# mLSTM state stage: spread falls copied by ScalarE and multiplied by GpSimd; band masks written within the job stream

## What was changed

The fall is copied from `side[0]` by ScalarE into SBUF (two free columns of HX), and the bank is free after the copy (`fallread`). GpSimd multiplies the copy with the queries. The outputs wait for the products. The three copies that fill BAND move from the start of each windowed attention to behind the epilogue of an earlier job of the same layer.

```diff
+    def fall(d):
+        return HX[:, 6 + d, :]
...
         def falls(i, d):                       # TensorE
             if (i, d) != (0, 0):
-                pe.wait_ge(*step("qa", i - (d == 0), 1 - d))
+                pe.wait_ge(*step("fallread", i - (d == 0), 1 - d))
             spread(side[0], i, d, AROW[:, 0:LAT]).then_inc(*pe.mark("ma", i, d))
...
             if h == 1:                         # scores(h)
-                pe.wait_ge(*step("qa", 3, 1))
+                pe.wait_ge(*step("fallread", 3, 1))
...
                 pe.wait_ge(*step("mixed", h - 1))   # outs(h)
+            pe.wait_ge(*step("qa", i, 1))
...
     def mlstm_act(act, A):
+
+        def falls(i, d):
+            act.wait_ge(*step("ma", i, d))
+            if i:
+                act.wait_ge(*step("qa", i - 1, d))
+            A(fall(d), side[0][:, :], AF.Copy, scale=1.0).then_inc(*act.mark("fallread", i, d))
+
+        falls(0, 0)
+        falls(0, 1)
         for i in range(4):
             for d in range(2):
                 act.wait_ge(*step("mst", i, d))
                 A(CST[:, i, state_from(d)[0], d, :], state_psum(d, 0), AF.Copy, scale=1.0).then_inc(*act.mark("state0", i, d))
             act.also("state0", i)
+            if i + 1 < 4:
+                falls(i + 1, 0)
+                falls(i + 1, 1)
...
-        def queries(i, d):                     # VectorE
-            dve.wait_ge(*step("ma", i, d))
-            TT(QA[:, i, d, :], LQ[:, i, :], side[0][:, :], ALU.mult).then_inc(*dve.mark("qa", i, d))
...
         weights(0)
-        queries(0, 0)
-        queries(0, 1)
         for i in range(4):
             if i + 1 < 4:
                 weights(i + 1)
             chain(i)
-            if i + 1 < 4:
-                queries(i + 1, 0)
-                queries(i + 1, 1)
...
+                        if j.kind == "silu" and (j.more["dst"], j.more["at"]) == ("GA", 3):
+                            dve.wait_ge(*step("hlo", f"s{j.layer}", 1, POOL_LO[-1]))
+                            V.tensor_copy(BAND[:, 0, :], IDENT).then_inc(*dve.mark())
+                            V.tensor_copy(BAND[:, 1:3, :], CONST[:, 5:7, :]).then_inc(*dve.mark())
+                            V.tensor_copy(BAND[:, 3, :], ONES).then_inc(*dve.mark("band", f"win{j.layer}"))
...
             elif p[0] == "attn":
-                if w != "even":
-
-                    V.tensor_copy(BAND[:, 0, :], IDENT).then_inc(*dve.mark())
-                    V.tensor_copy(BAND[:, 1:3, :], CONST[:, 5:7, :]).then_inc(*dve.mark())
-                    V.tensor_copy(BAND[:, 3, :], ONES).then_inc(*dve.mark("band", w))
...
+            elif p[0] == "mlstm":              # GpSimd
+                for i in range(4):
+                    for d in range(2):
+                        pool.wait_ge(*step("fallread", i, d))
+                        nc.gpsimd.tensor_tensor(QA[:, i, d, :], LQ[:, i, :], fall(d), ALU.mult).then_inc(*pool.mark("qa", i, d))
```

## The computation

```python
def step(state, inp):
    C, n, m = state
    qc, kc, vc, ic, fc = inp
    b = jnp.cumsum(fc, axis=-1)
    logw = jnp.where(lower, b[..., :, None] - b[..., None, :] + ic[..., None, :], -jnp.inf)
    log_inter = b + m[..., None]
    m_t = jnp.maximum(log_inter, jnp.max(logw, axis=-1))
    w_inter = jnp.exp(log_inter - m_t)
    s = jnp.einsum('bhtd,bhsd->bhts', qc, kc) * jnp.exp(logw - m_t[..., None])
    num = w_inter[..., None] * jnp.einsum('bhvd,bhtd->bhtv', C, qc) + jnp.einsum('bhts,bhsv->bhtv', s, vc)
    den = w_inter * jnp.einsum('bhd,bhtd->bht', n, qc) + jnp.sum(s, axis=-1)
    h = num / jnp.maximum(jnp.abs(den), jnp.exp(-m_t))[..., None]
    return mlstm_state_update(state, kc, vc, ic, b), h
```

## The kernel as it stood

| | before |
|---|---|
| median of 3 runs | 2659.6 us (2650.29 to 2662.57) |
| profiled execution, its own time | 2654.18 us |
| its span | 2652.4 us |
| mean granted TensorE clock | 0.965 |
| TensorE busy | 2459.0 us (93%) |
| VectorE busy | 1545.1 us (58%) |
| ScalarE busy | 947.9 us (36%) |
| GpSimd busy | 190.3 us (7%) |
| chain that ended last, by engine | PE 82%, DVE 9%, ACT 4%, DMA 3%, POOL 1%, issue 1% |

### One profiled run, no edit

One profiled execution on the slowest core, in us unless ns is written; L12 is line 12 of the kernel. 1 busy time (PEld: TensorE's weight loads), 2 busy tenths in 40 slices (PEclk: granted clock), 3 DMA queues, 4 the chain that ended last, 5 costly groups with the idle time before them and its releaser, 6 DMA issues.

```text
span 2652.4 us, 33704 instructions
## 1 busy us (share of the span) xinstructions
PE 2459.0 (93%) x13758; PEld 1967.3 (74%) x13758; DVE 1545.1 (58%) x2428; ACT 947.9 (36%) x1699; POOL 190.3 (7%) x149
## 2 busy tenths in 40 slices
PE   4998898989999999989998889999989989989997
PEld 2875565678888888868886767877768866858765
DVE  4256578638757576665426578878753256363464
ACT  3355556523222121234233332322344135343352
POOL 0000001002101011100000011101100000000010
PEclk8999899999999999999999999999989989999899
DMA  6233200022332332211120144454321120112301
GB/s 233 80 120 114 84 1 1 9 87 88 100 115 98 118 109 95 99 56 64 64 80 1 43 141 157 164 168 145 127 64 59 63 75 1 48 40 86 109 1 64
DMA packets 65994, 223.61 MB, mean 84 GB/s; under 512 B 7216, under 2 KB 10928, under 8 KB 65072
## 3 DMA queue, kind: packets, MB, share of 16 engines
q1 hardware_dynamic: 63648, 214.65, 24.0%
q10 hardware_dynamic: 2192, 6.82, 0.7%
HBM read 219.34 MB, written 2.10 MB: 83 GB/s over the span
## 4 chain that ended last, share of the span: by engine, by line
PE 82%; DVE 9%; ACT 4%; DMA 3%; POOL 1%; issue 1%; SPq 0%; ACTq 0%; DVEq 0%
PE pair L1084 21%; PE pair L1085 20%; PE pair L1086 20%; PE pair L1251 5%; PE side L1300 3%; PE pair L1287 2%; DMA RAW<-in_w 2%; DVE T L1950 2%; ACT T L1697 1%; PE side L1287 1%; PE pair L1110 1%; DVE ACC L1939 1%; DVE WL L1799 1%; PE pair L763 1%; PE pair L1262 1%
## 5 line engine op out<-in xcount | busy, mean ns | idle before, releaser
L1084 PE MATMUL pair<-HH,WH 128*128 128x512 f32 (+1 forms) x2496 | 887.3, 355 | 44.6 <-DVE HL L1958 36.5
L1085 PE MATMUL pair<-HL,WH 128*128 128x512 f32 (+1 forms) x2496 | 872.7, 350 | 0.0
L1086 PE MATMUL pair<-HH,WL 128*128 128x512 f32 (+1 forms) x2496 | 871.9, 349 | 0.0
L1799 DVE TENSOR_TENSOR WL<-RAW,WH 128x1024 fp32r<-128x1024 f32 (+4 forms) x286 | 314.2, 1099 | 524.3 <-ACT WH L1399 513.8
L1399 ACT CAST WH<-RAW 128x1024 fp32r<-128x1024 f32 (+4 forms) x286 | 271.4, 949 | 889.3 <-DMA RAW<-in_w 887.0
L1084 PEld LDWEIGHTS pair<-HH,WH 128*128 128x128 f32 x2496 | 478.7, 192 | 129.7 <-DVE HL L1958 48.5
L1086 PEld LDWEIGHTS pair<-HH,WL 128*128 128x128 f32 x2496 | 479.4, 192 | 59.8
L1085 PEld LDWEIGHTS pair<-HL,WH 128*128 128x128 f32 x2496 | 480.5, 192 | 58.3 <-issue 1.2
L1939 DVE SCALAR_TENSOR_TENSOR ACC<-MODW,CVF,ACC 128x512 f32<-128x512 f32 x336 | 305.5, 967 | 0.0
L1084 PE MATMUL pair<-DH,WH 128*128 128x512 f32 (+1 forms) x624 | 227.9, 365 | 11.8 <-POOL DL L2311 10.4
L1085 PE MATMUL pair<-DL,WH 128*128 128x512 f32 (+1 forms) x624 | 220.8, 354 | 0.0
(11 more groups left out here) (317 smaller groups left out, 2563.7 us busy)
## 6 DMA issues: line engine op xcount, KB each, us to landing
RAW<-in_w SPq DMA_DIRECT2D x250, 512.0 KB, 3.5
MODW<-in_w SPq DMA_DIRECT2D x96, 512.0 KB, 4.3
RAW<-in_w SPq DMA_DIRECT2D x48, 384.0 KB, 3.0
RAW<-in_w SPq DMA_DIRECT2D x16, 256.0 KB, 2.6
DFL<-in_dft_lat ACTq DMA_DIRECT2D x4, 1024.0 KB, 7.2
X<-in_x SPq DMA_DIRECT2D x1, 3072.0 KB, 15.9
out_x<-X SPq DMA_DIRECT2D x8, 256.0 KB, 2.0
RAW<-in_w SPq DMA_DIRECT2D x8, 192.0 KB, 2.4
```

The source lines that it names most:

```text
L1084: mm(out[0:j.m, c:e], wh[k], a, start=k == 0, stop=False)
L1085: mm(out[0:j.m, c:e], wh[k], b, start=False, stop=False)
L1086: ins = mm(out[0:j.m, c:e], wl[k], a, start=False, stop=k == j.k - 1)
L1799: TT(WL[:, j.n % NRING, 0:c], RAW[:, j.n % NRING, 0:c], WH[:, j.n % NRING, 0:c].bitcast(F32), ALU.subtract).then_inc(*dve.mark("lo", j.n))
```

## On the chip

Change in run time: -0.37%.

| | before | after |
|---|---|---|
| median | 2656.48 us (20 runs, 2648.95 to 2664.96) | 2648.09 us (20 runs, 2641.83 to 2652.36) |
| ratio | | 0.9963, 95% interval [0.9954, 0.9973] |
| span of the profiled execution | 2652.4 us | 2641.6 us |
| mean granted TensorE clock | 0.965 | 0.968 |
| GpSimd busy | 190.3 us | 200.6 us |

What follows compares the result with a forecast made beforehand. The prediction took TensorE (93% busy) to bound the kernel, with the change acting where it waits; 4.5 + 0.6 + 2 + 0.5, about 7.5 us or 0.3%, gave 2652 us, range 2643 to 2662.

Steps and rivals of the forecast that it cites:

- The hand-overs: mLSTM state stage: with ScalarE freeing side bank 0, states start about 1.5 us earlier in each of three hand-overs, 4.5 us.
- The first pair: mLSTM state stage, first hand-over, (0,0) to (0,1): gives about 0.6 us.
- The clock: State stage: two of four stages ran at lowered TensorE clock after idle times; shorter idle times save part, 2 us.
- GpSimd off the path: State stage: GpSimd's products cost about 1.36 us, two per pair in about 7 us; nobody needs them before the outputs.
- The bands: Second windowed attention: three band copies lie between VectorE's Y and the first matmul; moving them saves about 0.5 us.
- ScalarE's DMA issues hide the copies: Earlier windowed attention: ScalarE's DMA issues hide the three band copies there.
- the shifted idle times would bring the lower clock into the heads' stage: Heads' stage: 40 us at 1.5 times would add 20 us, ending at about 2672 us; slower had chance 0.06.

## Afterwards

### Why the prediction was right

**The cause, outright.** TensorE was late with the states of each pair of heads because PSUM bank `side[0]` was released behind VectorE's chain of state updates. Only then could TensorE write the second row of falls into the bank (the second spread, 1.08 us), and the states stood behind it. Releasing the bank ahead of the end of the chain took the state stage of the mLSTM, from its first spread to the first running maximum of the heads' stage, from 34.9 to 26.7 us, 8.2 us. The median fell by 8.4 us, from 2656.48 to 2648.09 us (ratio 0.9963, interval [0.9954, 0.9973]). With the copy kept on ScalarE but made to wait for the chain, the stage took 32.8 us; with no copy at all, but VectorE's product of the first direction put ahead of the chain, 29.1 us. So it is the time of release, not the engine, that carries most of the gain. These stage times are of one profiled execution each; the times of whole runs agree with them but are too coarse to tell 2 us apart.

**The hand-overs: 1.5 us each, 4.5 us, were forecast.** A hand-over runs from the first states matmul of one pair of heads to that of the next. At full clock one took 7.35 us before (states at 1410.39 and 1417.74) and 5.97 us after (1405.26 and 1411.23): 1.4 us each, 4.1 us for the three. The forecast said that the second spread and the chain would end together, near 1409; in the trace after, both ended at about 1405.2 to 1405.3, with a copy of 0.60 us. In the last hand-over the spread ended 0.9 us ahead of the states, which waited for the chain alone.

**The first pair: 0.6 us forecast.** Ahead of its states the bank passes from the first direction's spread to the second's. The states began 5.33 us after the first spread before (1394.02 - 1388.69) and 4.58 us after it now (1393.37 - 1388.79): 0.75 us.

**The clock: 2 us forecast, 3.3 us found.** This term was sized too small. Two stretches of states ran partly at 1.2 GHz (granted 0.66 and 0.75); after the change all ran at 1.00. What is left of the 8.2 us beside 4.1 and 0.75 is 3.3 us, and with VectorE's product still releasing the bank behind the chain, but TensorE's idle time filled with repeated transposes, the stage shrank by 2.9 us. The forecast had read the first of them rightly, 5.06 us against 3.40 us for the like one at full clock, 1.66 us. The second cost as much: from the last states to the first running maximum it was 5.84 us before and 4.22 us after, 1.62 us. The forecast counted only part of the two as recoverable, and all of it came back. The Trainium skill, "TensorE: Matmul & The Clock Gate", section "What's actually happening", says that an idle array goes to 1.2 GHz and that the moment of a change depends on a monitor that runs free of the kernel. The trace fits this: before, an idle time of 2.26 us was followed by a stretch granted 0.66 once and 1.00 the next time. No run here shows the monitor itself.

**GpSimd off the path: right.** Its product took 1.27 us (1.36 us was forecast), and nobody waited for it. But the forecast never asked whether GpSimd was needed: with ScalarE's copy and the product left on VectorE, behind the chain, the stage was 26.7 us all the same. The Trainium skill, "PSUM — Partial Sum Buffer", section "The four PSUM rules", has it that GpSimd has no access to PSUM, so that its product needs the copy. No run here gave GpSimd an operand in PSUM: its product reads `LQ` and the copy in `HX`, both in SBUF.

**The bands: 0.5 us forecast, not resolved.** The moved copies, which fill the mask tile BAND, shorten the way from VectorE's Y to the first band matmul of the second windowed attention by 0.57 us. With only the band copies moved the ratio was 0.9991, interval [0.9978, 1.0004], which holds no change as well as 3 us. That ScalarE's DMA issues hide the copies in the first windowed attention was forecast too, and is seen: ScalarE's first exponential came 3.51 us behind Y before and 3.53 us with only the band copies moved.

**The sum** was put at about 7.5 us (its terms add up to 7.6), or 0.3%; the measured fall is 0.37%. That the shifted idle times would bring the lower clock into the heads' stage did not happen: the first 14.6 us of it were granted 1.00, and the first 64 us 0.97 in both kernels. Part of the agreement in the sum is luck, as the hand-overs were put 0.4 us too high and the clock 1.3 us too low. The forecast time of 2652 us is 3.9 us above the measured 2648.09 us, and 3.1 us of that come from its base: the three runs it started from had a median of 2659.6 us, the twenty 2656.48 us.

**What the two profiles alone would have told wrongly.** Their spans differ by 10.8 us. Of it 8.2 us are the state stage and 3.5 us the second windowed attention (82.3 us before, 78.8 us after), while the first took 1.0 us more. In the second, 79.0 us was also seen with the bands unmoved: the length of the stretch at 1.2 GHz there varies from one execution to the next.

### What to carry to other kernels

When TensorE waits for a PSUM bank, ask what stands ahead of the reader in its engine's queue, not how long the reader takes: here a product of 0.68 us cost 1.4 us a round because it stood behind a chain of 1.6 us. Try the order first: moving one product won 5.8 us of the stage (3.2 us of the median) without another engine, and the copy by an idle engine won 2.4 us more. Where TensorE idles for 2 to 3 us in a loop, count the matmuls behind the idle time at either clock, since closing the gap gave back another 3 us of 8.

### What the runs showed of the hardware

- The same idle time does not always cost clock. Idle times of 2.26, 2.26 and 3.22 us before gave 0.66, 1.00 and 0.75; the same idle times with only the band copies moved gave 0.67, 1.00 and 0.75; with ScalarE's copy made to wait for the chain 2.36, 2.37 and 3.32 us gave 0.66, 1.00 and 1.00. Idle times of up to 1.8 us were followed by 1.00 in the changed kernel.
- The stretch at 1.2 GHz at the start of the first windowed attention varied enough to make that attention take between 101.3 and 109.3 us in eight profiled executions, one of each kernel, as much as the whole effect of the change. The shortest had a mean granted clock of 0.93, the longest 0.83; the cause of the length was not tried.
- One execution was granted 0.95 all through the stage and not one of the two levels, and its time, 2653.79 us, was not longer than that of its neighbours at a higher mean clock (2652.3 to 2660.3 us). From 900 to 1100 us it ran 1160 matmuls, as many as the kernel before at 1.00; in the state stage its spreads took 1.11 us against 1.08 us.
- VectorE's updates of the chain took 0.34 us each with GpSimd's product beside them and 0.34 us without.
